# Scan products of two heads: one block diagonal product of 128 by 128, or two of 64 by 64 in opposite corners

### Which function is being tuned?

```python
def wkv_scan(s0, r, decay, k, v, kk, b, reverse, emit):
    def step(s, inp):
        r_t, w_t, k_t, v_t, kk_t, b_t = inp
        sa = jnp.einsum('bhij,bhj->bhi', s, kk_t)
        s = s * w_t[:, :, None, :] - sa[..., None] * b_t[:, :, None, :] + v_t[..., None] * k_t[:, :, None, :]
        y = jnp.einsum('bhij,bhj->bhi', s, r_t) if emit else None
        return s, y
    s_final, ys = lax.scan(step, s0, xs, reverse=reverse)
```

### Which lines change?

A function `pairs` writes each product as two: the lower 64 partitions and the lower 64 columns of the left factor with the lower 64 partitions of the right one, and the same for the upper ones. The results go to the partitions where they stood before. All buffers, their zeros, the waits and the other engines' work are the same. The transposes, the sums with `tri` and `LW` and the filler products stay as they are.

```diff
@@ -1363,6 +1363,11 @@
 
             @block.tensor
             def _(pe):
+                def pairs(to, c0, n, left, right, start=True, stop=True):
+                    for hb in HALF:
+                        mm = pe.matmul(to[hb, c0:c0 + n], left[hb, hb], right[hb, :], start=start, stop=stop)
+                    return mm
+
                 def sums(n, d):
                     s, b, f = e[d], bank[d], F[d][n % 3]
                     pe.wait_ge(s[f"loaded{n % 3}_"], 64 * (n // 3 + 1))
@@ -1399,7 +1404,7 @@
                             pe.wait_ge(s["a_out"], 6 * n + 6)
                             pe.wait_ge(s["kb_out"], 2 * n + 2 - x)
                             for h in range(NP2):
-                                mm = pe.matmul(b[to][:, h * P:(h + 1) * P], KB[d][:, x, h, :], As[d][:, h, :, :].rearrange("p x t -> p (x t)"), start=True, stop=True)
+                                mm = pairs(b[to], h * P, P, KB[d][:, x, h, :], As[d][:, h, :, :].rearrange("p x t -> p (x t)"))
                             mm.then_inc(s["grams"], 1)
 
                 def step(n, k):
@@ -1413,10 +1418,10 @@
                             pe.wait_ge(s["parts"], 4 * n + 4)
                         for h in range(NP2):
                             if k in (2, 3, 6):
-                                mm = pe.matmul(bank[d][1][:, h * P:(h + 1) * P], SS[d][:, h, :], MR[d][:, h, :, :].rearrange("p x t -> p (x t)"), start=True, stop=True)
+                                mm = pairs(bank[d][1], h * P, P, SS[d][:, h, :], MR[d][:, h, :, :].rearrange("p x t -> p (x t)"))
                             else:
                                 of = {1: mid[d][:, h, :], 5: far[d][:, h, :]}.get(k, MR[d][:, h, 1, :])
-                                mm = pe.matmul(bank[d][1][:, h * C:(h + 1) * C], (SX if k == STEPS else SS)[d][:, h, :], of, start=True, stop=True)
+                                mm = pairs(bank[d][1], h * C, C, (SX if k == STEPS else SS)[d][:, h, :], of)
                         mm.then_inc(s["step_mm"], 1)
 
                 def mix_w(n):
@@ -1428,9 +1433,8 @@
                             if emits(n - 1):
                                 pe.wait_ge(s["y_out"], n - CCH)
                         for h in range(NP2):
-                            hc = slice(h * C, (h + 1) * C)
-                            pe.matmul(b[3][:, hc], AR[d][n % 2][:, 0, h, :], S[d][n % 2][:, h, :], start=True, stop=False)
-                            mm = pe.matmul(b[3][:, hc], GK[d][n % 2][:, h, 0, :], F[d][n % 3][:, 1, h, :], start=False, stop=True)
+                            pairs(b[3], h * C, C, AR[d][n % 2][:, 0, h, :], S[d][n % 2][:, h, :], True, False)
+                            mm = pairs(b[3], h * C, C, GK[d][n % 2][:, h, 0, :], F[d][n % 3][:, 1, h, :], False, True)
                         mm.then_inc(s["w_mm"], 1)
 
                 def mix_u(n):
@@ -1439,7 +1443,7 @@
                         pe.wait_ge(s["w_out"], n + 1)
                         pe.wait_ge(s["ready"], 8 * n + 8)
                         for h in range(NP2):
-                            mm = pe.matmul(b[3][:, 256 + h * C:256 + (h + 1) * C], TT[d][n % 2][:, h, :], Wm[d][:, h, :], start=True, stop=True)
+                            mm = pairs(b[3], 256 + h * C, C, TT[d][n % 2][:, h, :], Wm[d][:, h, :])
                         mm.then_inc(s["u_mm"], 1)
 
                 def mix_s(n):
@@ -1447,19 +1451,18 @@
                         s, b, f = e[d], bank[d], F[d][n % 3]
                         pe.wait_ge(s["u_out"], n + 1)
                         for h in range(NP2):
-                            hc = slice(256 + h * C, 256 + (h + 1) * C)
-                            pe.matmul(b[3][:, hc], qk[d][n % 2][:, 0, h, :], f[:, 1, h, :], start=True, stop=False)
-                            mm = pe.matmul(b[3][:, hc], qk[d][n % 2][:, 1, h, :], Un[d][:, h, :], start=False, stop=True)
+                            pairs(b[3], 256 + h * C, C, qk[d][n % 2][:, 0, h, :], f[:, 1, h, :], True, False)
+                            mm = pairs(b[3], 256 + h * C, C, qk[d][n % 2][:, 1, h, :], Un[d][:, h, :], False, True)
                         mm.then_inc(s["s_mm"], 1)
 
                 def mix_y(n, d, h):
-                    s, b, hc = e[d], bank[d], slice(h * C, (h + 1) * C)
+                    s, b = e[d], bank[d]
                     if h == 0:
                         pe.wait_ge(s["s_out"], n + 1)
                         pe.wait_ge(s["gr"], 2 * n + 2)
-                    pe.matmul(b[3][:, hc], AR[d][n % 2][:, 1, h, :], S[d][n % 2][:, h, :], start=True, stop=False)
-                    pe.matmul(b[3][:, hc], GK[d][n % 2][:, h, 1, :], F[d][n % 3][:, 1, h, :], start=False, stop=False)
-                    mm = pe.matmul(b[3][:, hc], GR[d][n % 2][:, h, :], Un[d][:, h, :], start=False, stop=True)
+                    pairs(b[3], h * C, C, AR[d][n % 2][:, 1, h, :], S[d][n % 2][:, h, :], True, False)
+                    pairs(b[3], h * C, C, GK[d][n % 2][:, h, 1, :], F[d][n % 3][:, 1, h, :], False, False)
+                    mm = pairs(b[3], h * C, C, GR[d][n % 2][:, h, :], Un[d][:, h, :], False, True)
                     if h == NP2 - 1:
                         mm.then_inc(s["ys_mm"], 1)
```

### What did one profiled run look like?

One profiled execution on the slowest core, in us unless ns is written; L12 is line 12 of the kernel. 1 busy time (PEld: TensorE's weight loads), 2 busy tenths in 40 slices (PEclk: granted clock), 3 DMA queues, 4 the chain that ended last, 5 costly groups with the idle time before them and its releaser, 6 DMA issues. The chain is left out here.

```text
span 4754.1 us, 63678 instructions
## 1 busy us (share of the span) xinstructions
PE 4256.0 (90%) x24609; PEld 3578.0 (75%) x24609; DVE 2155.6 (45%) x3952; ACT 1521.3 (32%) x3236; POOL 820.1 (17%) x725
## 2 busy tenths in 40 slices
PE   7999797998899975999999978998895988999998
PEld 2889786997799962999998933446795766888786
DVE  3233475334522238667777755465312554111234
ACT  2111254555511126333333341004312554212133
POOL 0000352110100751433344342001000000000000
PEclk9999898999999986999999979998897989999999
DMA  8233442102332667111111151204224132111121
GB/s 318 74 108 112 110 86 52 26 21 97 116 103 92 216 212 260 28 28 48 48 47 41 27 171 35 83 36 173 93 93 163 48 113 76 49 49 49 38 87 70
DMA packets 291224, 438.55 MB, mean 92 GB/s; under 512 B 76980, under 2 KB 210709, under 8 KB 286400
## 3 DMA queue, kind: packets, MB, share of 16 engines
q1 hardware_dynamic: 290664, 429.81, 28.5%
q10 hardware_dynamic: 288, 5.07, 0.3%
HBM read 315.76 MB, written 124.03 MB: 93 GB/s over the span
## 5 line engine op out<-in xcount | busy, mean ns | idle before, releaser
L387 PE MATMUL g_acc<-g_wh,l_x_high 128*128 128x320 f32 (+5 forms) x1824 | 593.7, 325 | 37.8 <-DVE g_wl L53 32.8
L387 PE MATMUL g_acc<-g_wl,l_x_high 128*128 128x320 f32 (+5 forms) x1824 | 591.7, 324 | 0.0
L387 PE MATMUL g_acc<-g_wh,l_x_low 128*128 128x320 f32 (+5 forms) x1824 | 591.6, 324 | 0.0
L387 PEld LDWEIGHTS g_acc<-g_wh,l_x_high 128*128 128x128 f32 x1824 | 347.5, 191 | 46.0 <-DVE g_wl L53 35.2
L387 PEld LDWEIGHTS g_acc<-g_wl,l_x_high 128*128 128x128 f32 x1824 | 348.0, 191 | 2.7
L387 PEld LDWEIGHTS g_acc<-g_wh,l_x_low 128*128 128x128 f32 x1824 | 347.3, 190 | 2.3
L435 DVE COPY g_o<-g_acc 128x320 f32<-128x320 f32 (+6 forms) x120 | 62.7, 523 | 574.9 <-PE g_acc L387 529.5
L411 ACT COPY g_o<-g_acc 128x320 f32<-128x320 f32 (+6 forms) x120 | 54.5, 454 | 770.2 <-PE g_acc L387 703.8
L3085 PE MATMUL ffi_acc<-l4a_x_high,ffi_wh 128*128 128x512 f32 x704 | 275.1, 391 | 11.8 <-DVE ffi_wl L53 11.8
L3085 PE MATMUL ffi_acc<-l4a_x_low,ffi_wh 128*128 128x512 f32 x704 | 274.8, 390 | 0.0
L3085 PE MATMUL ffi_acc<-l4a_x_high,ffi_wl 128*128 128x512 f32 x704 | 274.7, 390 | 0.0
(11 more groups left out here) (514 smaller groups left out, 10102.3 us busy)
## 6 DMA issues: line engine op xcount, KB each, us to landing
scan_F<-s_FE SPq DMA_DIRECT2D x160, 192.0 KB, 3.8
s_FE<-feat_f SPq DMA_DIRECT2D x10, 2304.0 KB, 7.8
ffi_w<-in_w_ffn_in SPq DMA_DIRECT2D x44, 512.0 KB, 3.8
g_cu<-s_U SPq DMA_DIRECT2D x24, 768.0 KB, 5.4
pj_o<-s_O SPq DMA_DIRECT2D x26, 512.0 KB, 4.6
front_w<-in_attn_ada_w SPq DMA_DIRECT2D x8, 1536.0 KB, 12.2
front_w<-in_rec_ada_w SPq DMA_DIRECT2D x8, 1536.0 KB, 12.4
g_wr<-in_w_ffn_out SPq DMA_DIRECT2D x44, 256.0 KB, 2.6
```

The source lines that it names most:

```text
L387: mm = pe.matmul(acc[r][:, 0:it["n"]], left, right, start=(k == 0 and q == 0), stop=(k == kt - 1 and q == 2))
```

### How long did it take before?

| | us |
|---|---|
| time, median of 3 runs | 4753.07 (4752.85 to 4768.99) |
| span of the profiled execution | 4754.1 |
| TensorE matmuls busy | 4256.0 (90%), 24609 |
| TensorE weight loads busy | 3578.0 (75%), 24609 |
| VectorE busy | 2155.6 (45%) |
| ScalarE busy | 1521.3 (32%) |

### What was predicted before the run?

The prediction took TensorE to bound the scan, busy 816.68 of 859 us. From 4753 us it took 90 for W, U and S and added 16 for passages between sizes: 4679, given as 4680 us, range 4620 to 4930.

### Did it help?

The kernel now needs 1.2% less time.

The changed kernel takes 4704.12 us against 4758.13 us for the kernel before, each the median of four runs (three of the four runs before are those of the first table): ratio 0.9882, 95% interval 0.9866 to 0.9897, 54 us less. The profiled executions span 4702.3 and 4754.1 us. The last output of the scan leaves for memory 50.7 us earlier (2707.0 against 2757.7 us, last start of the stores), so the scan holds nearly all of the difference.

What follows compares the result with a forecast made beforehand.

Steps and rivals of the forecast that it cites:

- What a product costs in corners: Products split into two corners working at the same time: those of 64 columns need half their time, those of 128 the same.
- The term of W, U and S, 90 us: Dense part of a chunk: 1600 matmuls at 0.112 us hold 179 us, of which 90 us would go.
- The steps, counted as nothing: Products of the steps halve too, but VectorE and ScalarE hand over to TensorE at each step, so nothing was counted.
- The passages between sizes, 16 us: About eight passages a chunk between full size work and corners, 0.1 us each, add 16 us in 20 chunks.
- The way to a slower kernel: Corners take turns: 1600 matmuls of 128 columns become 3200, 180 us more, 4930 us; chance of any slower kernel 0.40.
- a case between: Only the loads of the two corners take turns, about 4765 us; no chance of its own given.
- The third risk, a lower granted clock: A less filled TensorE array is granted a lower clock; called a smaller risk, with no size or chance of its own.

### Why was the prediction right in sign and near in size, and where its sum failed?

**The main cause.** Two products of 64 by 64 in opposite corners of TensorE's array run at the same time. A group of 16 full size matmuls of 64 columns took 1.90 us, the same work as 32 small ones took 1.15 us, and with neighbours in the queue put in the same corner it took 1.54 us and the kernel 4754.6 us, against 4704.1 us for the change and 4758.1 us before. A corner alone needed 0.058 us for a load and matmul against 0.11 for full size, so that smaller loads by themselves, two to a product, would have bought nothing. The shorter products came off the time only where TensorE was the limit. In a chunk at full clock these are the stretch from the Gram products to step 2 (10.21 us became 8.96) and steps 5 and 6 (7.99 became 7.38), while the stretch from step 7 over W and the transposes to U grew by 0.26. The other part is in the stretches in which the clock was low: in the 14 chunks that were timed one by one they cost 14.7 us less.

**What a product costs in corners: right.** The forecast put loads and matmuls at 0.82 to 0.92 ns a column, which with both corners at work gives products of 64 columns half their time and those of 128 the same. After the change products of 64 columns take half (0.058 us for two small matmuls, 0.11 for one of full size) and those of 128 columns the same (64 in 3.71 us, 32 in 3.74 before). That both corners work at once had been an assumption without a row of this kernel behind it.

**The term of W, U and S, 90 us: mis-sized.** It was worked out from the busy time of TensorE in all three, since nothing waited in front of those matmuls. S alone with corners made the kernel 15 to 30 us faster (4737.1 us), where its part of the sum was 36: the middle, 23 us, is 13 less. W and U alone, 54 us of the sum, gave nothing: ratio 0.9999, 0.9990 to 1.0009. A window of the kernel before, from W to the end of the transposes and of U and the KB copies that follow, would have told (length, busy us of matmuls, of loads, of VectorE, and so on):

```profile
2532.86:2544.60 11.74, 10.85 (x92) 9.85 (x92) 10.66 (x25) 5.78 (x14) 0.00 (x0) 1.00 0.35 85
```

TensorE was busy 10.85 us of 11.74, and VectorE 10.66. Two engines were near their limit side by side, and the mean over the whole scan, 609 of 859 us for VectorE, hid it. With TensorE's part shortened the transposes waited for VectorE: 5.10 us from the first transpose to U instead of 3.95. The proof is by taking VectorE's work away: with its scaled operands written for one pair of heads instead of four, the same corners in W and U made the kernel 35.6 us faster (4727.3 to 4691.7 us), 18 us of it in chunks at full clock.

**The steps, counted as nothing: missed.** It was argued that the steps hang on VectorE and ScalarE. With corners in the steps, the Gram products and Y alone the kernel took 4720.5 us, 37 us less. At full clock a chunk of that run is 1.11 us shorter, 15.5 us in the 14 chunks: 0.96 us in step 1 and Y and 0.61 in steps 5 and 6, less 0.5 elsewhere. With S in corners too, only the 0.61 is left of these, since step 2 then waits for VectorE's transposes. The rest comes from the granted clock, which falls to 1.2 GHz for 3 to 10 us in several chunks. There a full size group of 16 takes 3.62 us instead of 1.90, and TensorE becomes the limit of the steps. In 14 chunks such stretches cost 18.9 us before the change, 4.2 us after it and 3.7 us in the run with corners in steps, Grams and Y only. 14.7 of the 54 us are this: the clock still falls, but for 41 us in all instead of 61, and a us of it costs less. That it costs less because there is less TensorE work to lengthen is argued, not shown. Y's products stand between those of the steps, and no run tells their share apart.

**The passages between sizes, 16 us: about right.** Each was put at 0.1 us, eight in a chunk, and the changed kernel's timeline has eight. From the transposes to the Gram products the change has 1.15 us instead of 1.06, and from the Gram products to S, full size to corners, the run with S alone has 3.67 instead of 3.57. These are 0.09 and 0.10 us. The Trainium skill, TensorEngine Tiling, "Key Properties", says that a change of the tiling mode drains TensorE; 0.09 and 0.10 us are in keeping with that.

**The way to a slower kernel: did not come.** It needed corners that take turns, 180 us more in the products of 128 columns; a case between, about 4765 us and given without its working, needed loads that take turns. But two loads and two matmuls start within 0.058 us, the time that one corner needs alone. The Trainium skill, TensorEngine Tiling, "Key Properties", says that tiles load and multiply in parallel, and the trace agrees (32 small matmuls of 64 columns in 1.15 us). The third risk, a lower granted clock, did not come either: its mean over the profiled execution is 0.939 before and after.

So the forecast, 73 us faster, was near the 54 us measured through errors that partly cancel: 54 us too much in W and U, 13 too much in S, and nothing for the steps, the Gram products and Y, which alone gave 37 us. That they cancel so nearly was luck. The parts overlap (at full clock S alone gives 1.09 us in a chunk, steps, Grams and Y alone 1.11, the full change 1.65), so that no single split of the 54 us is exact.

### What carries over to other kernels?

A block diagonal product of 64 columns in float32 can be written as two products in opposite corners, next to each other in the queue, for half of TensorE's time (0.058 us a load and matmul for both corners, 0.11 at full size); at 128 columns nothing is gained. Before the saved time is counted, look at each stretch for a second engine that is busy nearly all of it, in windows of a few us and not in the mean of the stage. A fall of the clock can make TensorE the limit where it is not at full clock, and then shorter TensorE work pays there too (18.9 us of slow stretches became 4.2).

### What did the hardware show beyond that?

- Matmuls start out of the order of the queue when they are in different corners. With neighbours in one corner, a matmul of S in the lower corner started at 2511.22 us, while Gram products that stand before it started in the upper corner at 2511.32, 2511.43 and 2511.54 us. The Trainium skill, TensorE: Matmul & The Clock Gate, "The mechanism", has matmuls start and end in strict order; the starts in this run differ, and the measurement decides.
- Both corners wrote the same bank of the accumulator memory, in different partitions, at the full rate of two in 0.058 us.
- In float32 a load and matmul of 128 columns takes the same 0.11 us in a corner as at full size, while 64 columns take half of it in a corner, 0.058 us, and at full size 0.11 us as well.
